# Gates on ScalarE, 64 candidate sums, and a new attention order in a decoder block with product-key experts

## What was changed

1. The gates: VectorE no longer multiplies them in. After the transposes ScalarE copies them as a column table (gates), and multiplies one one-hot by eight activations per batch, one token (128x128) each, in place.
2. The candidates: of the 16 x 16 sums only 64 are formed, in four groups (rank 0 by 16, ranks 1 to 3 by 8, 4 to 7 by 4, 8 to 15 by 1), in which the 16 best must lie; the two ranks are worked out from the position by a few small VectorE operations. The selectors are stored with the slot as the last index, and their sum is taken as four pairwise additions, not two reductions.
3. Attention: projections are made a stage earlier and go last in TensorE's stage, their squares and norms follow in the next. ScalarE's and VectorE's orders follow.
4. Loads: the mask comes with the GLU, the first bias apart from the others; the merge weights are stored in DRAM by tile of 128 columns, two tiles of each are loaded from block 40 of attention on and the others during the merge; w_out and w_pq are loaded during the merge into the space of `mix`, which now lasts to the end.

```diff
-                    e.tensor_tensor(out=cand[:].rearrange("p h (r c) -> p h r c", r=16),
...
+                    for at, r0, nr, ncol in ((0, 0, 1, 16), (16, 1, 3, 8), (40, 4, 4, 4), (56, 8, 8, 1)):
+                        e.tensor_tensor(out=cand[:, :, at:at + nr * ncol].rearrange("p h (r c) -> p h r c", r=nr),
+                                        in0=v3[:, :, 0, r0:r0 + nr].unsqueeze(3).to_broadcast([128, 8, nr, ncol]),
+                                        in1=v3[:, :, 1, 0:ncol].unsqueeze(2).to_broadcast([128, 8, nr, ncol]), op=ALU.add).then_inc(cand_ok, 1)
...
@@ experts, scalar, route
-                        e.wait_ge(e_ok, 48 * b)
-                    for i in range(3):
+                        e.wait_ge(e_ok, 32 * b)
+                    e.copy(out=gates[b % 2][:], in_=P6b[:, 256:384]).then_inc(rep, 1)
+                    for i in range(2):
                         e.copy(out=R[:, i, :, :], in_=P6b[:, i * 128:(i + 1) * 128].unsqueeze(2).to_broadcast([128, 128, 8])).then_inc(rep, 1)
-                    yield from pad(1 + MM_LAG)
-                    for t in range(MAP_STEPS):
-                        for q in BATCHES[t]:
+                    yield from pad(2)
+                    for t in range(MAP_STEPS + MM_LAG - 1):
+                        for q in BATCHES[t] if t < MAP_STEPS else ():
+                            n = 16 * b + q
+                            e.wait_ge(e_ok, 2 * n + 1)
...
+                            for j in range(8):
+                                ins = e.activation(out=E[n % NE][:, 1, j, :], in_=E[n % NE][:, 1, j, :], func=AF.Copy, scale=gates[b % 2][:, 8 * q + j:8 * q + j + 1])
+                            ins.then_inc(e_gate, 1)
+                        for q in BATCHES[t - MM_LAG + 1] if t >= MM_LAG - 1 else ():
                             for half in range(2):
...
@@ experts, vector, route
-                    e.tensor_tensor(out=oh[1][:], in0=io16, in1=cf[:].unsqueeze(3).to_broadcast([128, 8, 16, 16]), op=ALU.is_equal).then_inc(sel_ok, 1)
+                    e.tensor_tensor(out=oh[1], in0=rk, in1=cf[:].unsqueeze(2).to_broadcast([128, 8, 16, 16]), op=ALU.is_equal).then_inc(sel_ok, 1)
...
-                            e.tensor_reduce(out=trin[:, i, :].rearrange("p (h j) -> p h j", h=8), in_=oh[i][:], axis=AX.X, op=ALU.add).then_inc(trin_ok, 1)
+                    for w in (8, 4, 2):
+                        vorder.did(e.tensor_tensor(out=both[:, :, 0:w, :], in0=both[:, :, 0:w, :], in1=both[:, :, w:2 * w, :], op=ALU.add))
+                        vorder.hold(e)
...
-                            e.wait_ge(e_ok, 3 * n + 1)
-                            e.tensor_tensor(out=E2, in0=E2, in1=ks[2], op=ALU.mult).then_inc(e_ok, 1)
@@ attention, the items; sync
-                u, i = (B + 4) // 4, (B + 4) % 4
+                u, i = (B + 5) // 4, (B + 5) % 4
...
+                    e.wait_ge(p_done, 40)
+                    e.wait_ge(wm_cast, 256)
+                    for i, src in ((0, wga_b), (1, wat_b)):
+                        for n in range(2):
+                            e.dma_start(out=wm[i][:, n, :, :], in_=src[n]).then_inc(wm_in, 16)
...
@@ merge, sync
+                    for n in range(2, 8):
+                        for i, src in ((0, wga_b), (1, wat_b)):
+                            e.dma_start(out=wmr[i][:, n - 2, :, :], in_=src[n]).then_inc(wmr_in[n > 3], 16)
+                    e.wait_ge(wcast, 48)
+                    load_rows(e, w_o, wo_b.rearrange("(k p) n -> p k n", p=128), 8, wo_in)
+                    load_rows(e, wq, wq_b.rearrange("(k p) n -> p k n", p=128), 8, wq_in)
```

More of the change, by code:

```diff
@@ L645, in build_nc @@
         w_v = mw[:, 12288:14336].rearrange("p (k n) -> p k n", k=8)
+        maskt = mw[:, 14336:16384].bitcast(F32)
+        bias_in = [sem("mask_and_first_bias_in"), sem("other_biases_in")]
+        wm = [sbuf(s1, "wm%d" % i, [128, 2, 8, 128], BF16) for i in range(2)]
         wqkv_in = [sem("w_qk%d_in" % a) for a in range(4)]
@@ L663, in build_nc, with _ @@
             with nc.Block() as block:
+                @block.sync
+                def _(e):
+                    e.dma_start(out=maskt, in_=mask_t).then_inc(bias_in[0], 16)
                 @block.gpsimd
@@ L798, in outs, with values @@
                 return n // 3 * 5 + n % 3 * 2
+            def values(B):
+                return (B + 2) // 16 if B % 16 == 14 and B < NBK - 2 else None
             with nc.Block() as block_:
@@ L803, in _ @@
                 def _(e):
+                    e.dma_start(out=BM[:, 0, :], in_=bias_t[:, 0, :]).then_inc(bias_in[0], 16)
                     e.dma_start(out=esink[:], in_=sinks).then_inc(att_small, 16)
-                    for a in range(4):
-                        e.dma_start(out=BM[:, a, :], in_=bias_t[:, a, :]).then_inc(bias_in, 16)
+                    for a in range(1, 4):
+                        e.dma_start(out=BM[:, a, :], in_=bias_t[:, a, :]).then_inc(bias_in[1], 16)
+                    e.wait_ge(p_done, 40)
[3 more added lines that the diff above has]
+                            e.dma_start(out=wm[i][:, n, :, :], in_=src[n]).then_inc(wm_in, 16)
                     e.wait_ge(ao_out, NBK)
@@ L833, in free @@
                             e.wait_ge(*done[bank])
[L835 to L842, removed]
+                    for B in range(-5, NBK + 1):
+                        if 0 <= B + 1 < NBK:
+                            c, a, n = block(B + 1)
+                            if (B + 1) % 4 == 0:
+                                e.wait_ge(qk_out, outs(3 * ((B + 1) // 4 + 1)))
+                            if B + 1:
+                                e.wait_ge(sc_add, adds(B + 1))
+                            for kb in keys(B + 1):
+                                kb0 = (n - 1 + kb) * 128
+                                for j in range(2):
+                                    ins = e.matmul(P[kb][:, j * 256:(j + 1) * 256], lhsT=kT[:, a, kb0:kb0 + 128],
+                                                   rhs=qbd[(B + 1) // 4 % 2][:, j, (B + 1) % 4, :], start=True, stop=True)
+                            ins.then_inc(sc_mm, 1)
+                        if 0 <= B < NBK:
+                            c, a, n = block(B)
+                            e.wait_ge(p_done, B + 1)
+                            if B == 0:
+                                e.wait_ge(pool_set, 4)
+                            if B % 16 == 0:
+                                e.wait_ge(v_out, 2 * (c + 1))
+                            if B >= 2:
+                                e.wait_ge(ob_ok, B - 1)
+                            for hh in range(4):
+                                for kb in keys(B):
+                                    ins = e.matmul(P[4 + B % 2][:, hh * 65:(hh + 1) * 65], lhsT=PTs[B % 2][:, kb, hh * 128:(hh + 1) * 128],
+                                                   rhs=v_all[:, n - 1 + kb, a, :], start=kb == keys(B)[0], stop=kb == 1)
+                            ins.then_inc(av_mm, 1)
+                        it = item(B - 1)
+                        if it:
+                            m = it[0]
+                            e.wait_ge(qk_sq, m + 1)
+                            if m:
+                                e.wait_ge(rs_done, m)
+                            e.matmul(P[6][:], lhsT=blk1_bf[:], rhs=sq[m % 2][:], start=True, stop=True).then_inc(ms_mm, 1)
+                        if 0 <= B - 1:
+                            e.wait_ge(ob_ok, B)
+                            if B >= 2:
+                                e.wait_ge(ao_out, B - 1)
@@ L843, in scores @@
                             for j in range(2):
[L844 to L848, removed]
+                                t0 = (B - 1) % 4 * 256 + j * 128
+                                ins = e.transpose(out=PT[:, t0:t0 + 128], in_=ob[(B - 1) % 2][:, j * 128:(j + 1) * 128], identity=id_bf[:])
@@ L849, in _ @@
+                            ins.then_inc(at_tr, 1)
                         it = item(B)
@@ L875, in _ @@
                                 done[bank] = (v_out, 2 * c + h + 1)
[L876 to L902, removed]
                 @block_.scalar
                 def _(e):
[L906 to L910, removed]
+                    e.wait_ge(pool_set, 1)
+                    for B in range(-5, NBK + 1):
+                        it = item(B - 1)
                         if it:
@@ L927, in _ @@
                             e.activation(out=PTs[n % 2][:, k0:2, :], in_=tmpS[n % 2][:, k0:2, :], func=AF.Exp).then_inc(p_done, 1)
[L928 to L940, removed]
                 @block_.vector
                 def _(e):
[L944 to L949, removed]
+                    vec.did(e.tensor_scalar(out=qgs[:], in0=qgc[:], scalar1=0.125, scalar2=None, op0=ALU.mult))
+                    vec.hold(e)
+                    e.wait_ge(pool_set, 3)
+                    for B in range(-5, NBK + 1):
                         if 0 <= B + 1 < NBK:
@@ L1032, in _ @@
                             e.wait_ge(mg_mul, i - 1)
```

(53 more changed lines are left out.)

122 lines of the change are left out of this document (71 added, 51 removed).

## What the kernel has to compute

```python
xn = rms_norm(h, ln1_g)
u_s5, q, k, v, gate_logits = split(xn @ w_in)             # 512, 1024, 256, 256, 2048
g_s5, g_attn = split(sigmoid(gate_logits + b_gate))
y_attn = sliding_window_attention(q, k, v, ...) @ w_attn_branch   # 16 heads, 4 KV heads, window 128, blocks of 128
h = h + (g_s5 * (s5_mixer(u_s5) @ w_s5_branch) + g_attn * y_attn) @ w_out
xn2 = rms_norm(h, ln2_g)
# product-key experts, per token and each of 8 heads:
s = einsum('thkd,hknd->thkn', (xn2 @ w_query), sub_keys)  # two lists of 128 scores
vals, idx = top_k(s, 16)
cand = vals[:, :, 0, :, None] + vals[:, :, 1, None, :]    # 16 x 16 sums
best, pos = top_k(cand, 16)
i1 = take(idx[:, :, 0], pos // 16); i2 = take(idx[:, :, 1], pos % 16)
gate = softmax(best)
out = sum over the 128 slots of gate * gelu(x . u[expert]) * v[expert],  expert = 128 * i1 + i2
```

## The kernel as it stood

| what | value |
|---|---|
| measured time | 3826.47 us median of 3 (3585.26 to 3863.34) |
| profiled execution | 3584.61 us, span of the slowest core 3583.0 us |
| busy: PE, DVE, ACT, POOL | 2698.2 (75%), 2336.1 (65%), 1113.4 (31%), 471.4 us (13%) |
| granted TensorE clock, mean | 0.879 on that core, 0.880 on both dies (median) |
| GLU's end | POOL waits 51.2 us for its own DMA issues (L663); every engine, the DMA queue too, begins attention at 503 us |
| attention from 600 us on | PE's mean-square products (L894) wait 34.9 us for the squares (ACT, L914) |
| 1580 to 1720 us | PE 116.93, DVE 113.57, ACT 32.11 us busy |
| 1720 to 2000 us | PE 243.49, DVE 263.13, ACT 95.55 us busy |
| 3110 to 3400 us | PE 290.00 us busy, DVE 98.19 |

### One profiled run, no edit

One profiled execution on the slowest core, in us unless ns is written; L12 is line 12 of the kernel. 1 busy time (PEld: TensorE's weight loads), 2 busy tenths in 40 slices (PEclk: granted clock), 3 DMA queues, 4 the chain that ended last, 5 costly groups with the idle time before them and its releaser, 6 DMA issues.

```text
span 3583.0 us, 51809 instructions; the slowest of 8 cores (3533.1 to 3583.0 us)
## 1 busy us (share of the span) xinstructions
PE 2698.2 (75%) x14984; PEld 1356.1 (38%) x14984; DVE 2336.1 (65%) x5884; ACT 1113.4 (31%) x1848; POOL 471.4 (13%) x442
## 2 busy tenths in 40 slices
PE   3523935654945434477889999999989999999998
PEld 1311413332424323333334444444444444444443
DVE  5665315553204999658999889998988987433333
ACT  4421214443114344412333323333333333211111
POOL 3323010000311222111111021011011101000000
PEclk8756968786978776689899999999999999999999
DMA  4258969423167554497656777666776766775663
GB/s 104 65 85 120 115 91 116 77 48 94 36 144 195 152 147 115 155 256 190 196 177 194 230 238 226 215 203 215 220 236 206 223 218 194 230 223 188 194 194 128
DMA packets 350111, 595.95 MB, mean 166 GB/s; under 512 B 34752, under 2 KB 180416, under 8 KB 335296
## 3 DMA queue, kind: packets, MB, share of 16 engines
q1 hardware_dynamic: 313712, 423.48, 38.1%
q0 software_dynamic: 36128, 169.16, 23.6%
HBM read 568.76 MB, written 185.07 MB: 210 GB/s over the span
## 4 chain that ended last, share of the span: by engine, by line
PE 40%; DVE 16%; issue 5%; DMA 5%; ACT 2%; SPq 2%; POOL 1%; DVEq 0%; ACTq 0%; POOLq 0%
PE P L1433 18%; PE P L1423 18%; PE P L1407 2%; DVE hbuf L1641 2%; DMA s_sb<-sd 1%; DMA Uall<-ub 1%; PE P L1375 1%; DVE hbuf L1623 1%; DVE two L1604 1%; DVE oh L1577 1%; DVE E L1604 1%; DVE trin L1591 1%; SPq L1276 1%; DMA two<-sk_b 1%; DVE E L1607 1%
## 5 line engine op out<-in xcount | busy, mean ns | idle before, releaser
L1433 PE MATMUL P<-hbuf 128*128 128x512 bf16 x4096 | 990.1, 385 | 90.7 <-DVE hbuf L1641 79.6
L1423 PE MATMUL P<-xgo,Uall 128*128 128x512 bf16 x4096 | 986.3, 384 | 43.7 <-DMA Uall<-ub 43.7
L1505 ACT ACTIVATE late<-P 128x512 bf16<-128x512 f32 x512 | 305.9, 598 | 1136.3 <-PE P L1423 1110.0
L1433 PEld LDWEIGHTS P<-hbuf 128*128 128x128 bf16 x4096 | 400.5, 99 | 604.1 <-issue 147.4
L1423 PEld LDWEIGHTS P<-xgo,Uall 128*128 128x128 bf16 x4096 | 396.2, 99 | 495.1 <-issue 72.2
L1623 DVE TENSOR_TENSOR hbuf<-late,wq 128x512 bf16<-128x512 bf16 x512 | 238.4, 466 | 301.6 <-ACT late L1505 297.8
L1641 DVE TENSOR_TENSOR hbuf<-P,hbuf 128x512 f32<-128x512 f32 x476 | 326.9, 687 | 114.2 <-PE P L1433 113.9
L1493 ACT CAST stg<-P 128x512 bf16<-128x512 f32 x512 | 275.7, 593 | 391.3 <-PE P L1407 390.4
L1309 POOL TENSOR_TENSOR oh<-oh,idxf 128x2048 bf16<-128x2048 bf16 x32 | 132.5, 4140 | 312.8 <-DVE oh L1574 271.3
L1318 POOL DMA_DIRECT2D mapd<-stg x64 | 36.0, 563 | 945.7 <-ACT stg L1493 945.4
L859 PE MATMUL P<-xnT,mix 128*128 128x512 bf16 x384 | 108.8, 434 | 56.7 <-POOL v_all L815 51.0
(11 more groups left out here) (228 smaller groups left out, 3527.7 us busy)
## 6 DMA issues: line engine op xcount, KB each, us to landing
Uall<-ub SPq DMA_DIRECT2D x512, 256.0 KB, 3.5
hbuf<-vb SPq DMA_DIRECT2D x512, 256.0 KB, 4.4
mapd<-stg POOLq DMA_DIRECT2D x64, 1024.0 KB, 6.0
wq<-mapd SPq DMA_DIRECT2D x64, 1024.0 KB, 7.4
ub<-peer_u POOLq DMA_DIRECT2D x32, 1024.0 KB, 11.6
vb<-peer_v POOLq DMA_DIRECT2D x32, 1024.0 KB, 12.2
sd<-Uall SPq DMA_DIRECT2D x16, 1024.0 KB, 7.3
s_sb<-sd SPq DMA_DIRECT2D x16, 1024.0 KB, 8.4
```

Of the source, the lines that this page charges most:

```text
L1423: ins = e.matmul(P[S % 2][:], lhsT=Ub[S % NU][:, k * 128:(k + 1) * 128], rhs=xg[g % 2][:, :, k, :], start=k == 0, stop=k == 7)
L1433: ins = e.matmul(P[2 + p.n % 2][:], lhsT=Wb[:, t % 16, (p.o // 2) * 128:(p.o // 2 + 1) * 128], rhs=Vb[:, t % 16, (p.o % 2) * 512:(p.o % 2 ...
L1505: e.activation(out=Ab[S % 3], in_=P[S % 2][:], func=AF.Gelu).then_inc(gel, 1)
```

## Measured

The kernel now needs 3.9% less time.

The change made the kernel faster: the ratio to the kernel before is 0.961, 95% interval 0.956 to 0.965. The profiled execution took 3441.0 us (3584.6 before), the slowest core's span is 3439.4 us (3583.0), 143.6 us less. The median of four runs is 3550 us (3441 to 3728), beside 3706 us for the kernel before; in some executions of either kernel the cores of one die run at a lower granted clock, and the ratio leaves those out.

A forecast was written before the change was run, and what follows sets the result against it. VectorE was taken as the bound before the U tiles. Savings 60 + 19 + 28 + 65 + 35 + 15 = 222 us off 3585 us gave 3363 us, stated as 3370 us, range 3280 to 3600.

The forecast's parts named there:

- Attention, 60 us forecast: In attention, TensorE's idling for kT (45.4 us) and the squares (34.9 us) mostly goes with the new order: 60 us.
- 19 us for the merge weights: At the merge, 21.0 us of waiting for weights; the first two tiles now arrive during attention: 19 us off.
- the idle time ahead of attention: At the start of the attention block little can go, as every engine and the DMA queue start late together.
- Loads at the start of the experts: At the experts' start TensorE idles 39 us during fetches; x and the keys remain to fetch, so 28 us go.
- The stretch before the first U tile: Before the U tiles start, VectorE saves 22 us of about 95 a block, over three and a half blocks: 65 us.
- The first premise: Before the U tiles start, VectorE is the bound: 151.4 us busy of 170.
- The second premise: ScalarE, 102 us busy of 300, has room for the gates' 33 us a block.
- The price of the gates: On ScalarE, eight 128x128 operations took 2.07 us, so the gates cost 33 us a block.
- The stretches after the first U tile: In the first 420 us, 35 of TensorE's 60 us idle go; later, with TensorE 96% busy, 15 us.
- VectorE's pieces: Per block VectorE loses gate products (11 us), searches get 8 us cheaper, packed selectors and sums save some 6 us.
- the arithmetic for the ranks: On VectorE, the extra rank arithmetic takes 3 us a block.
- The strongest way to slower: Gates stand unhidden between one-hots and map product in all 256 batches: 530 us, giving 3890 us; slower had chance 0.04.

## Afterwards

### Why the prediction was right in its direction and too large

The forecast was 222 us off a profiled execution of 3585 us, "I say 3370", with 0.87 for faster by over 2%. The kernel became faster by 3.9% (ratio 0.961, 0.956 to 0.965): the profiled execution went from 3584.6 to 3441.0 us, 144 us less. The gain has three causes: the attention order with earlier merge weights (77 us), the smaller searches and packed selectors on VectorE, which TensorE waits for less once the U tiles run (about 50 us), and the earlier loads of w_out and w_pq (16 us). Of the missing 78 us, 71 are missing in one stretch, that of heads and routes before the first U tile: 65 us were to go there, and it grew by 6. Moving the gates to ScalarE cost 32 us of it and so cancelled the 27 us that the router's other changes gave there.

- Attention, 60 us forecast, and 19 us for the merge weights: right, 77 us came. TensorE's waits for kT and the squares, 110 us together, fell to 41, and 20 us of waiting for exponentials came in their place. From the first to the last projection 334.7 us became 279.1 (-56), from there to the merge 44.0 became 22.8 (-21), of which the wait for the merge weights is 18 (21.0, then 3.1). That little of the idle time ahead of attention would go, since all engines start together, held too: 51.0 us before, 45.4 us after.
- Loads at the start of the experts, 28 us forecast: 16 us came. The wait for w_out, 22.6 us, is gone, but the one for the keys (sk_b), 25.8 us, is 29.8 us now. In the 48 us ahead of the first query product TensorE is still busy only 11.9 us: x, of 2 MB, is loaded first, and the keys behind it land about 40 us after their issue. The kernel after has this wait on cores 1, 3, 4 and 6 (28.6 to 31.4 us) and hardly on the others (2.6 to 5.1 us), and the cores that have it are the four that end last (3422 to 3439 us, the others 3374 to 3395). So the keys' load very likely still costs the slowest core time; no run tried to take it away.
- The stretch before the first U tile, 65 us forecast: this is the step that failed. It went from 468 to 474 us. The forecast took VectorE for its bound, so that 22 us saved a block on three and a half blocks, 77 us, would be time saved, and it took only some 12 us off for ScalarE, which "has room". VectorE's busy time did fall by 78 us (345 of 469 us, then 267 of 474), but neither premise held.
- The first premise, VectorE as the bound: with the gates on VectorE and all else as changed, VectorE was busy 42 us less than with the whole router as before, and the stretch fell by only 27 us (from 471 to 444 us, medians of the cores). With half of the query products left out besides, it fell by a further 20 us on the slowest core, so TensorE's work for the heads is on the path as well.
- The second premise, room on ScalarE: it was read in the U stage (102 us busy of 300). In the stretch itself ScalarE was 191 us busy of 469 before and 334 of 474 after, which is still not full. What costs is that the one-hots must pass through ScalarE now, and that its gates stand between the heads' copies and the map's in its program. TensorE's map products waited 70 us before (58 of them for VectorE's one-hots), 101 us after (99 of them for ScalarE's gates and copies), and 48 us with the gates back on VectorE. That kernel took 3414 us in place of 3441, the stretch 444 us in place of 476 (medians); with seven of eight gate products left out the stretch took 429 us. Whether another order of ScalarE's work would avoid the wait was not tried. Without the gates' move the relief would have been worth 29 us, with seven eighths of the gates gone 44 us, not 65; what holds the other 430 us is open.
- The price of the gates, 2.07 us a batch: too low. Eight in a row take 2.44 us (busy time 626 us for 2048 of them, 306 ns each, 39 us a block against the 33 forecast). The price came from eight products out of PSUM (transposes), which averaged 272 ns.

The Trainium skill, page "ScalarE: Activation LUTs", section "What ACT_TABLE_LOAD costs", gives an activation with fixed scale and bias 186 ns and 0.833 ns per element, 93 ns more for a scale read from a tile, and an overlap of 93 ns between neighbours. By that rule eight of 128 elements are an estimated 2.43 us; the trace agrees, with 389 ns for the median one and 2.44 us for eight.

- The stretches after the first U tile, 35 us forecast in the first 420 us and 15 us later: right in sum, 54 us came, but not in its parts, so that the sum fits is in part luck. The first 808 U products took 471 us before (up to 2000 us) and 450 after: 21 us came there and 33 later. In that first part TensorE's waits for VectorE's sums (hbuf) fell from 44 to 23 us, while its waits for the loads of U tiles stayed (38 us before, 40 after). Later, where TensorE was 96% busy already, its waits for VectorE's sums (hbuf and two) fell from 45.5 to 16.8 us. With the router of before and all else changed the stretch to the last map product took 1559 us, with 64 sums and packed selectors 1510 us, and with the gates on ScalarE as well 1504 us. So the gain is that of the sums and selectors together, which no run separates; once these are in, the gates' move adds 6 us. On top of 256 sums it added 24.
- VectorE's pieces were priced well: a search over 64 values takes 219 ns where 256 took 419, a selector 1.22 us where the two took 2.28 and 4.35 us. Only the arithmetic for the ranks was too cheap, an extra 4.4 us a block (sum of its rows) against the 3 forecast, as one small operation of it took 2.06 us in the mean; it is the one described in the last section. The Trainium skill, page "VectorE: DVE Perf Modes", section "Mode 2×_1P", has two results a cycle for 16-bit operands with a step of one; the selector before was read with step zero along its last index, the new one is not, and the time of the first, 2.28 us, then 1.22, agrees with it.
- The strongest way to slower, gates unhidden in all 256 batches for 530 us, did not come: after the first U tile ScalarE's 2.44 us a batch lie beside TensorE's work. Leaving seven eighths of them out gained 5 us there and 48 us before it, where they are in part unhidden.

### What to carry to other kernels

Room on an engine must be read in the very stretch where the new work will land, and free time is not enough: ScalarE was 34% busy in the long stage and 41% in the short one, and had time left in both, but in the short one the next work of TensorE waited for the copies that now stood behind the gates. Two parts of a change that relieve the same engine are not to be added: the gates' move was worth 24 us of the long stretch with 256 sums and 6 us with 64, while its cost in the short stretch was 20 us and 32 us. When work is moved to an engine in small pieces that stand in one program order with other chains, count what the pieces delay, not only the busy time.

### What the runs showed of the hardware

A VectorE operation with two operands in SBUF that begins inside a product of GpSimd waits until it is done. In the kernel after, L1630 and L1631 have one shape and took 2059 and 278 ns in the mean; L1646, of as many elements, 1610 ns. The order in time of VectorE and then of GpSimd (start us, us, what) shows one that began inside a product of GpSimd (L1646) and one that did not (L1630, which was quick this time):

```profile
1855.48 0.28 DVE L1630 SCALAR_TENSOR_TENSOR rt_<-rf,rt_ 128x128 f32<-128x128 bf16 x1
...
1858.33 0.68 DVE L1701 TENSOR_TENSOR hbuf<-P,hbuf 128x512 f32<-128x512 f32 x1
1858.93 0.28 DVE L1642 TENSOR_REDUCE zz<-ee 128x8 f32<-128x128 f32 x1
1859.31 0.20 DVE L1644 RECIPROCAL zz<-zz 128x8 f32<-128x8 f32 x1
1859.62 2.44 DVE L1646 TENSOR_TENSOR trin<-ee,zz 128x128 bf16<-128x128 f32 x1
1861.98 0.41 DVE L1683 TENSOR_TENSOR hbuf<-late,mix 128x512 bf16<-128x512 bf16 x1
```

```profile
1858.22 3.69 POOL L1342 TENSOR_TENSOR ohs<-ohs,idxf 128x2048 bf16<-128x2048 bf16 x1 [3.82 <-DVE ohs L1637]
```

GpSimd's product runs from 1858.22 to 1861.91 us. L1701, with one operand in PSUM, and the reduction and the reciprocal with one operand keep their times inside it; L1646, with two in SBUF, ends 0.15 us after it. All cases on this core agree: the 11 of 16 L1630 and the 10 of 16 L1646 that began inside a GpSimd product ended 0.14 or 0.15 us after it, and the others took 0.28 and 0.29 us. The second selector in the kernel before (L1577, 4.35 us in the mean) was of this kind: 11 of 16 began inside a GpSimd product and ended 2.14 to 2.16 us after it, and the other 5 took 2.28 us. So such an operation does not run slower, it runs when the product is done. Once it was the other way: L1577 began 0.24 us ahead of a GpSimd product and took its 2.28 us, and the product took 5.95 us where the median one took 4.10.

The Trainium skill, page "GPSIMD Engine Reference", section "1. Specifications", says that GpSimd's SBUF interfaces are shared with VectorE, with contention when a VectorE instruction has two SBUF inputs; the trace agrees.

Among the runs with the new loads, each had cores that waited 2.6 to 9.3 us for the keys (three or four of the eight) and others that waited 23 to 32 us, and which cores they were changed from run to run; only the one with half the queries and the gates on ScalarE had two cores of the first kind and two in between. The cores with the short wait began heads and routes earlier and lost a part of the lead again: in the kernel after they took 477 to 487 us for the stretch and the others 473 to 475, with half the queries and the gates on VectorE 443 to 446 us and 423 to 428. In that last run TensorE waited 41.5 us for ScalarE's copies of the scores on one of the early cores and 23.8 us on the slowest. What decides which cores wait for the keys, and why the early ones are slower afterwards, was not tried.
